# A hybrid convolution and sparse-attention layer on eight cores: query jobs between the quarters of the front, weights in blocks, two accumulators and three job banks

## The edit

Front: the query jobs of a quarter follow its four kc jobs; hT is written by ACT for even tiles and by DVE for odd ones; ACT's squares run further ahead. K and V of the first group become loop jobs, of which 16 parts run in the compression and the rest in the first four compressed steps; the branch gates come before the compression. Loop: accumulators alternate between two banks, job banks are three (5 to 7), and each selected unit has one compressed step of the next segment inside it. All weights lie in DRAM as blocks in the order in which they are loaded, one transfer each. The diff, cut to its core:

```diff
 def _plan_steps():
+    def compressed(seg, G, hl, acc):
+        nonlocal c
+        step(seg, "c", G, hl, (0,), True, True, acc)
+        c += 1
+    def add(seg, kind, G, hl, banks, nxt=None):
+        nonlocal w
+        acc = w % 2
         for pos, rs in enumerate(banks):
...
+            step(seg, kind, G, hl, rs, pos == 0, pos == len(banks) - 1, acc)
+            if nxt is not None and pos == (0 if len(banks) == 3 else 2):
+                compressed(seg, nxt, hl, 1 - acc)
+        w += 1
...
-            if G < 15:
-                for nxt in ((0, 1), (2,), (3,), ())[hl]:
-                    add(G, "c", G + 1, nxt, [(0,)])
 def _plan_jobs(segs):
-    by_seg = {-1: []}
-    by_seg[-1] += [("kc", p, tg) for tg in range(4) for p in range(4)]
-    by_seg[-1] += [("Q", tg, h) for tg in range(3) for h in range(2)]
-    by_seg[-1] += [(kind, 0, tg) for tg in range(4) for kind in "KV"]
+    by_seg = {-2: [], -1: [(kind, 0, tg) for tg in range(4) for kind in "KV"]}
+    for tg in range(4):
+        by_seg[-2] += [("kc", p, tg) for p in range(4)]
+        by_seg[-2] += [("Q", tg, h) for h in range(2)] if tg < 3 else []
...
-            slot = 2 + k % 4 if seg < 0 else 6 + (k - n_front) % 2
+            slot = 2 + k % 4 if seg == -2 else 5 + (k - n_front) % 3
     def pe_front():
         for tg in range(4):
...
-        for _ in dense:
-            pass
+            if tg < 3:
+                for _ in range(16):
+                    next(dense)
-    def pe_compress():
+    def pe_compress(dense):
+        pe_gates()
...
-        pe_gates()
+        for _ in range(8):
+            next(dense)
         second(7)
+        for _ in range(8):
+            next(dense)
     def pe_pv(s):
-        P, acc = Pbs[s.n % 4], PS[3 + s.unit % 3]
+        P, acc = Pbs[s.n % 4], PS[3 + s.acc]
     def pe_attention(dense):
-        dense = pe_dense(DENSE, 2)
-            if s.kind == "w" and s.first and s.hl == 0 and s.tg == 0:
-                tensor.wait_ge(s_k, 8 * (s.g + 1))
-                tensor.wait_ge(s_v, 4 * (s.g + 1))
+            if s.kind == "w" and s.first and s.hl == 0:
+                tensor.wait_ge(s_k, 8 * s.g + 2 * s.tg + 2)
+                tensor.wait_ge(s_v, 4 * s.g + s.tg + 1)
     def act_front():
...
+                if tg < 3 and q % 2 == 0:
+                    act_hT(4 * tg + 4 + q)
+                if 4 * tg + q + 7 < 16:
+                    act_square(4 * tg + q + 7)
+    def dve_hT(tt):
+        vector.wait_ge(s_xT, tt + 1)
+        vector.tensor_copy(hT[:, :, tt * 128:(tt + 1) * 128], psbf(1).rearrange("p (k t) -> p k t", k=8)).then_inc(s_hTo, 1)
     def load_wa(i):
+        gpsimd.dma_start(out=wa[i % 4][:, :, :], in_=dr["w_att"][i]).then_inc(l_wa[i % 4], 16)
     def pool_front():
-        load_wa(0)
-        load_wa(1)
+        gpsimd.wait_ge(l_x[0], 16)
+        for i in range(3):
+            load_wa(i)
...
+        load_wa(3)
+        load_conv(0)
-    pe_front(), pe_compress(), pe_attention(), pe_tail()
+    dense_parts = pe_dense(DENSE, 3)
+    pe_front(), pe_compress(dense_parts), pe_attention(dense_parts), pe_tail()
```

More of the change, by code:

```diff
@@ L19 @@
 HD = 64
-N_IN = 9776
 NEG = -30000.0
@@ L85 @@
                  "fimp": [128, 16, 32]}
-_IN_SHAPES = {"x": [T, D], "w_in": [D, N_IN], "nw_b": [128, D], "conv_wT": [128, 8, 3], "conv_bT": [128, 8],
-              "peT_k": [64, 64], "peT_v": [64, 64], "w1k": [2048, 128], "w1v": [2048, 128],
-              "w2k": [128, 64], "w2v": [128, 64], "wpa": [D, D], "wpb": [D, D], "wo": [D, D], "fnw_b": [128, D]}
+_IN_SHAPES = {"x": [T, D], "nw_b": [128, D], "conv_wT": [128, 8, 3], "conv_bT": [128, 8],
+              "w_att": [14, 128, 8, 256], "w_conv": [8, 4, 128, 8, 128], "w_tail": [4, 4, 128, 8, 256], "w_gn": [128, 8, 48],
+              "wo": [2, 128, 8, 512], "pe_k": [128, 16, 2], "pe_v": [128, 16, 2], "w1k": [128, 16, 128], "w1v": [128, 16, 128],
+              "w2k": [128, 64], "w2v": [128, 64], "fnw_b": [128, D]}
 NX = 10
-Step = namedtuple("Step", "n kind G g tg hl pieces width first last unit c w")
+Step = namedtuple("Step", "n kind G g tg hl pieces width first last c w acc before")
 Piece = namedtuple("Piece", "kt r lo hi off")
@@ L96, with step @@
 CONV_UNITS = [0, 2, 2, 3, 0, 2, 2, 3, 0, 2, 2, 3, 1, 3, 3, 4]
-O_CONV = {"h": O_HA, "c": O_C, "a": O_ZA, "b": O_B}
 CONV_KINDS = "hcab"
+WA_BLOCKS = ["KC", "VC", ("Q", 0), ("KV", 0), ("Z", 0)]
+for _g in range(1, NG):
+    WA_BLOCKS += [("KV", _g), ("Q", _g), ("Z", _g)]
 def _plan_steps():
-    segs, n, unit, c, w = {}, 0, 0, 0, 0
-    def add(seg, kind, G, hl, banks):
-        nonlocal n, unit, c, w
+    segs, n, c, w = {}, 0, 0, 0
+    held = {}
+    def step(seg, kind, G, hl, rs, first, last, acc):
+        nonlocal n
         tg = G % 4
-        for pos, rs in enumerate(banks):
[L110 to L122, removed]
+        pieces, off = [], 0
+        for r in rs:
+            lo, hi = (0, 3) if kind == "c" else (max(0, r), min(3, r + 4) if kind == "w" else 3)
+            pieces.append(Piece(4 * tg + r, r, lo, hi, off))
+            off += 128 * (hi - lo + 1)
+        segs.setdefault(seg, []).append(
+            Step(n, kind, G, G // 4, tg, hl, tuple(pieces), off, first, last, c, w, acc, held.get(acc) if first else None))
+        n += 1
+        if last:
+            held[acc] = (kind, c if kind == "c" else w)
+    def compressed(seg, G, hl, acc):
[5 more added lines that the diff above has]
+        acc = w % 2
+        for pos, rs in enumerate(banks):
+            step(seg, kind, G, hl, rs, pos == 0, pos == len(banks) - 1, acc)
+            if nxt is not None and pos == (0 if len(banks) == 3 else 2):
+                compressed(seg, nxt, hl, 1 - acc)
+        w += 1
     for hl in range(4):
-        add(-1, "c", 0, hl, [(0,)])
+        compressed(-1, 0, hl, hl % 2)
     for G in range(16):
@@ L130, in _plan_steps @@
         for hl in range(4):
-            add(G, "s", G, hl, [(r,) for r in range(-4 * tg, 1)] + [(1, 3), (2,)])
-            if G < 15:
-                for nxt in ((0, 1), (2,), (3,), ())[hl]:
-                    add(G, "c", G + 1, nxt, [(0,)])
+            add(G, "s", G, hl, [(r,) for r in range(-4 * tg, 1)] + [(1, 3), (2,)], G + 1 if G < 15 else None)
     return segs
@@ L176, in _plan_jobs @@
             given[-1] = total
[L177 to L180, removed]
+        quota += [g1 - g0 for g0, g1 in zip([0] + given, given)]
         done = 0
@@ L183, in _plan_jobs @@
             done += _parts(kind)
-            at = -1 if seg < 0 else steps[[x >= done for x in given].index(True)].n
-            n_front = len(by_seg[-1])
+            at = -1 if seg == -2 else steps[[x >= done for x in given].index(True)].n
+            n_front = len(by_seg[-2])
             k = len(out)
-            slot = 2 + k % 4 if seg < 0 else 6 + (k - n_front) % 2
+            slot = 2 + k % 4 if seg == -2 else 5 + (k - n_front) % 3
             out.append(Job(k, seg, kind, a, b, count.get(kind, 0), at, slot))
@@ L196 @@
 JOBS, QUOTA = _plan_jobs(SEGS)
-FRONT = [j for j in JOBS if j.seg < 0]
-DENSE = [j for j in JOBS if j.seg >= 0]
+FRONT = [j for j in JOBS if j.seg == -2]
+DENSE = [j for j in JOBS if j.seg > -2]
 JOB = {(j.kind, j.a, j.b): j for j in JOBS}
@@ L212, in build_nc @@
     ov = out_d.rearrange("(tt p) d -> tt p d", p=128)
-    wv = {n: dr[n].rearrange("(kt p) c -> p kt c", p=128) for n in ("w_in", "wpa", "wpb", "wo")}
     tensor, scalar, vector, gpsimd, sync = nc.tensor, nc.scalar, nc.vector, nc.gpsimd, nc.sync
@@ L343, in build_nc @@
     s_zero, s_cw = sem("zero_rows"), sem("conv_w_half")
-    s_ms, s_rt, s_rs, s_xn, s_xT, s_hT = [sem(n) for n in ("meansq", "rms", "rrms", "xn", "xT", "hT")]
+    s_ms, s_rt, s_rs, s_xn, s_xT, s_hTe, s_hTo = [sem(n) for n in ("meansq", "rms", "rrms", "xn", "xT", "hT_even", "hT_odd")]
     s_gn, s_gat = sem("gn_mm"), sem("gates")
@@ L357, in build_nc @@
     s_po, s_xadd, s_fs, s_fq, s_fr, s_fo = [sem(n) for n in ("out_mm", "resid", "fmeansq", "frms", "frrms", "fout")]
[L360 to L367, removed]
+    wa_at = {name: (i % 4, i // 4 + 1) for i, name in enumerate(WA_BLOCKS)}
     def wa_last_job(i):
-        name = wa_blocks[i]
+        name = WA_BLOCKS[i]
         if name == "KC":
@@ L391, in pe_transpose_x @@
         if tt >= 2:
-            tensor.wait_ge(s_hT, tt - 1)
+            tensor.wait_ge((s_hTe, s_hTo)[tt % 2], tt // 2)
         pv = psbf(tt % 2)
@@ L405, in pe_dense @@
                     tensor.wait_ge(s_kco, 2 * jobs[pos - ring].i + 2)
-            elif j.seg == 0 and pos < 2:
+            elif j.seg > -2 and pos < 3:
                 tensor.wait_ge(s_gat, 2)
@@ L413, in pe_dense @@
                     (slot, _), c0, tg = wa_at["Q", j.a // 4], 128 * j.b, j.a % 4
-                    tensor.wait_ge(l_wa[slot], 16 * wa_loads(wa_blocks.index(("Q", j.a // 4))))
+                    tensor.wait_ge(l_wa[slot], 16 * wa_at["Q", j.a // 4][1])
                 else:
                     (slot, _), c0, tg = wa_at["KV", j.a], 0, j.b
```

(160 more changed lines are left out.)

## The program it belongs to

```python
h = rmsnorm(x, norm_w)
h_a, b_a, c_a, z_a, q, k_c, v_c, k_s, v_s, k_w, v_w, g_nsa, z_b, g_mix = split(h @ w_in)
y_a = (b_a * causal_conv3(c_a * h_a) * silu(z_a)) @ w_proj_a
kc, vc = compress(k_c), compress(v_c)      # blocks of 32 tokens, stride 16: silu((blk + pe) @ w1) @ w2
o_c, p_c = softmax_attention(q, kc, vc)    # "c": compressed
blocks = top8(sum over a group's heads of p_c @ overlap)
o_s = attention(q, k_s, v_s, only those blocks)    # "s": selected
o_w = attention(q, k_w, v_w, last 512 tokens)      # "w": window
o_b = sum over c, s, w of sigmoid(g_nsa) * o
y_b = (o_b * silu(z_b)) @ w_proj_b
out = rmsnorm(x + (sigmoid(g0) * y_a + sigmoid(g1) * y_b) @ w_out)
```

## Baseline

| what | value |
|---|---|
| time, median of 3 runs | 1201.06 us (1200.64 to 1201.33) |
| time of the profiled execution | 1199.28 us |
| span of its slowest core (of the others) | 1198.2 us (1193.9 to 1197.9) |
| busy: PE, ACT, DVE, POOL | 93%, 60%, 46%, 27% |
| chain of waits, share of the span: PE, DMA, ACT | 80%, 5%, 5% |
| waits of PE before 120 us: L395 on s_xn of DVE, L419 on s_hT of ACT | 17.3 us in 4, 16.1 us in 4 |
| waits of PE from 885 us: the longest, L605 on s_xr of DVE | 4.2 us |
| software DMA queue: packets, MB, share of the engines' span | 88656, 27.42, 24.1% |
| hardware DMA queue: packets, MB, share of the engines' span | 28989, 46.95, 13.2% |

### Its profile

How to read it: one execution, slowest core, us unless ns; L and a number is a source line. 1 busy time by engine, 2 the same in 40 slices (tenths; PEclk the granted TensorE clock), 3 DMA queues, 4 the chain that set the end, 5 groups by cost and what they waited for, 6 DMA issues and landing times.

```text
span 1198.2 us, 28432 instructions; the slowest of 8 cores (1193.9 to 1198.2 us)
## 1 busy us (share of the span) xinstructions
PE 1116.8 (93%) x9864; PEld 649.3 (54%) x9864; DVE 551.5 (46%) x1196; ACT 714.5 (60%) x1336; POOL 321.7 (27%) x349
## 2 busy tenths in 40 slices
PE   2798899999999999999999999999989999999995
PEld 1347566665666665666666565566544444444442
DVE  2534555544456454455453546655432223434344
ACT  4862677777766777767777765677761113332432
POOL 3311152152361612174505056162226000000000
PEclk9899899999999999999999999999999999999997
DMA  9985330006210400452040009240039931241224
GB/s 234 188 89 54 30 36 21 6 21 59 43 33 25 39 24 6 45 64 26 21 53 9 11 20 139 35 46 20 10 108 185 178 85 36 71 141 36 71 71 158
DMA packets 117782, 76.18 MB, mean 64 GB/s; under 512 B 63117, under 2 KB 110989, under 8 KB 117645
## 3 DMA queue, kind: packets, MB, share of 16 engines
q0 software_dynamic: 88656, 27.42, 24.1%
q1 hardware_dynamic: 28989, 46.95, 13.2%
HBM read 84.98 MB, written 16.78 MB: 85 GB/s over the span
## 4 chain that ended last, share of the span: by engine, by line
PE 80%; DMA 5%; ACT 5%; issue 4%; DVE 4%; POOL 1%; SPq 1%; DVEq 0%; ACTq 0%; POOLq 0%
PE psb L466 18%; PE psb L631 14%; PE psb L542 14%; PE psb L419 9%; PE psb L568 8%; PE psb L440 4%; DMA s_wt<-wpa 4%; PE psb L605 4%; PE psb L428 2%; PE psb L545 2%; DMA s_xt<-x 1%; PE psb L532 1%; PE psb L562 1%; ACT s_Pb L729 1%; PE psb L547 1%
## 5 line engine op out<-in xcount | busy, mean ns | idle before, releaser
L729 ACT ACTIVATE s_Pb<-psb 128x512 bf16<-128x512 f32 (+1 forms) x864 | 461.6, 578 | 183.7 <-PE psb L545 99.0
L466 PE MATMUL psb<-s_hT,s_wc 128*128 128x512 bf16 x1024 | 263.5, 380 | 7.0 <-DVE s_Q L804 2.2
L568 PEld LDWEIGHTS psb<-s_V,s_Pb 128*128 128x128 bf16 x3296 | 196.3, 98 | 126.1 <-issue 16.4
L568 PE MATMUL psb<-s_V,s_Pb 128*128 128x65 bf16 x3296 | 241.2, 193 | 5.6 <-ACT s_Pb L729 4.0
L542 PE MATMUL psb<-s_Q,s_KS 128*128 128x512 bf16 (+3 forms) x640 | 207.3, 348 | 1.7 <-DVE s_Q L804 1.7
L1038 POOL TENSOR_TENSOR s_prod<-s_O_st,s_coef 128x768 f32<-128x768 f32 x64 | 96.0, 1501 | 324.9 <-DVE s_coef L903 324.9
L419 PE MATMUL psb<-s_hT,s_wa 128*128 128x512 bf16 x512 | 132.5, 395 | 17.4 <-ACT s_hT L659 16.1
L466 PEld LDWEIGHTS psb<-s_hT,s_wc 128*128 128x128 bf16 x1024 | 94.6, 98 | 94.8 <-issue 12.5
L631 PE MATMUL psb<-s_hT,s_wt 128*128 128x512 bf16 x512 | 123.9, 386 | 4.3 <-DVE s_O_st L892 2.2
L542 PE MATMUL psb<-s_Q,s_KW 96*128 96x512 bf16 x448 | 118.4, 302 | 2.5 <-DVE s_V L800 2.5
L892 DVE COPY s_O_st<-psb 128x260 f32<-128x260 f32 x128 | 54.5, 426 | 135.2 <-PE psb L568 127.3
(11 more groups left out here) (124 smaller groups left out, 1466.4 us busy)
## 6 DMA issues: line engine op xcount, KB each, us to landing
s_xt<-x SPq DMA_DIRECT2D x16, 512.0 KB, 17.9
s_wc<-w_in POOLq DMA_DIRECT2D x32, 256.0 KB, 9.5
s_xr<-x SPq DMA_DIRECT2D x16, 512.0 KB, 5.3
out<-s_os SPq DMA_DIRECT2D x16, 512.0 KB, 3.8
s_wa<-w_in POOLq DMA_DIRECT2D x10, 512.0 KB, 9.1
scr_a<-s_oas SPq DMA_DIRECT2D x32, 128.0 KB, 1.8
scr_b<-s_obs SPq DMA_DIRECT2D x16, 256.0 KB, 2.2
s_wt<-w_in POOLq DMA_DIRECT2D x8, 512.0 KB, 22.3
```

The lines of the kernel that those rows point to most:

```text
L466: mm = tensor.matmul(bank[:, :], wc[s][:, k, :], hT[:, k, tcols(j.b)], start=(k == 0), stop=(k == 7))
L568: mm = tensor.matmul(acc[:, i * 65:(i + 1) * 65], P[:, at:at + 128], V2s[s.g % 2][:, p.kt, vb, :], start=(s.first and p.off == 0 and i == ...
L729: scalar.activation(P[:, 0:s.width], bank[:, 0:s.width], AF.Exp).then_inc(s_exp, 1)
```

## Measured

About level: a run takes 0.41% less time than it did.

The changed kernel takes 1195.87 us (median) against 1200.82 us before, a ratio of 0.9959 with a 95% interval of 0.9944 to 0.9974: about 5 us faster, where 26 us were forecast. The profiled execution took 1195.69 us, its slowest core 1194.6 us.

What follows compares the result with a forecast made beforehand. Up to about 120 us TensorE was taken to wait on ScalarE; in the attention loop TensorE was busy 194.47 of 200 us. Front, loop and tail summed as 1201 - 22 - 3 - 1 = 1175 us, range 1161 to 1188.

Steps and rivals of the forecast that it cites:

- The front: Stretch up to about 120 us, before the attention loop: query jobs, shorter quarters, key/value jobs and earlier tiles save 22 us.
- The six query jobs and shorter quarters: Front: query jobs leave their place behind the fourth quarter, saving 10.4 us; quarters of 13 us save another 5 us.
- an earlier start: Front: weights in blocks let the first tiles come perhaps 1 us sooner.
- The key and value jobs among compression and compressed scores: Front: moved jobs fill gaps and keep the clock of 0.66 at 120 to 130 up, some 6 us.
- The loop: Attention loop: 4 us gained, less 1 us for waits on the two accumulators, so 3 us saved.
- The first term: Attention loop: a third job bank has little to win with TensorE busy 194.47 of 200 us; 4 us taken there.
- The second term: Attention loop: waits on the two accumulators cost 1 us.
- The way to the other side: Loop: VectorE evacuating 60 compressed steps stalls half a microsecond each, besides late masks; over 30 us, about 1206; slower 0.07.
- The tail: After the attention loop: its work stays, its waits for transfers are worth about 1 us.

## Afterwards

### Why the prediction was wrong

The forecast was 1175 us, 26 us faster; the kernel took 1195.87 us, 5 us faster. The main cause: the change does save 15.2 us up to the first window score of the attention loop, but gives most of it back. Two accumulators passed a wait of VectorE for GpSimd on to TensorE, which cost 11.2 us in three short segments of the loop, while the other segments became 6.9 us shorter. Segment 0 grew by 3.9 us. The tail of the core that ends last grew by 3 us; there TensorE waits for the first tile of the convolution branch (ta). With GpSimd's wait removed by a third staging buffer, and the tail's weight blocks held back until ta has landed, the kernel took 1178.12 us.

The front was put at 22 us by its end. It gave 15.2 us at the first window score and 11.3 us at the end of segment 0. Its terms:

- The six query jobs and shorter quarters, 10.4 + 5 us, with 1 us from an earlier start: the last matmul of these 22 front jobs starts at 75.2 instead of 87.9 us (medians over the cores), so 12.7 of 16.4 us. The miss is the first quarter. It begins 2.4 us earlier (24.2 instead of 26.6 us), but the second begins at 42.9 instead of 42.1 us. The forecast put every quarter at 13 us; this one takes 18.7 us on average, the next two 13.5 and 12.2 us. In the chain of waits it ends behind VectorE's copies into hT (the transposed tokens) and its evacuations of keys and values, and goes back to a token tile: the sixth lands at 27.8 instead of 23.9 us (medians), and on core 1 the third weight block is now loaded from 8.6 us on, where it was loaded from 27.8 us on. Neither VectorE's order nor that of the loads was tried, so the cause of this miss stays open.
- The key and value jobs among compression and compressed scores, 6 us from filled gaps and a clock that stays up: undoing that alone, on the kernel with the staging buffer and the held blocks, ended segment 0 3.9 us later. The gain is real and a third smaller than forecast. Part of it goes with the clock: from 100 to 140 us the granted clock was 0.91 to 1.00 with the jobs joined and 0.83 to 0.91 without. On the slowest core it did not rise over the kernel before: 0.91 in that stretch in both.
- What the forecast left out: these jobs put three evacuations of 0.7 us each per compressed step into VectorE's queue, between the chains that free the accumulators. TensorE then waits for accumulators at the first window steps, 2.4 us on average, and segment 0 takes 34.2 instead of 30.3 us from its first window score. With the keys evacuated by ScalarE that came to 31.6 us, with 1.3 us of such waits, and segment 0 ended 2.1 us sooner. The rest of the 3.9 us is not explained; the clock is not the difference, since on the slowest core it is at 1.2 GHz for 6.8 us there before and after.

The loop was put at 4 us gained by the third job bank and 1 us lost by two accumulators. The first term is borne out by the waits: TensorE waited 9.5 us for job banks to be evacuated before (slowest core), and not at all with three. The bank alone was not tried; with GpSimd's wait removed, segments 1 to 15 take 732.4 us, against 736.6 us with three accumulators, two job banks and the old order, so the three together gain 4.2 us. The second term was mis-sized: with GpSimd's wait the same segments take 743.6 us, 11.2 us more, and TensorE's waits for accumulators come to 14.5 us on the slowest core, where they were 0.9 us. The step that failed was to read the accumulator's release as VectorE's own work. Its chain of copy, maximum, reciprocal and product takes some 1.2 us; but its first instruction writes a staging buffer that GpSimd must have read, GpSimd takes 14 us for that behind each segment, and in segments 4, 8 and 12, which lasted 27 to 34 us before, VectorE came to that point 4.5 to 6.45 us too early. The old order placed the first compressed step behind the whole first selected unit and had a third accumulator, so a late evacuation held nobody up.

The way to the other side that was named, stalls of 0.5 us at each of the 60 compressed steps, had the right bank and the wrong releaser and spread: the stalls on that release are three, of 3.5, 3.4 and 1.6 us, in the three short segments, and the clock fell with each of them (0.94, 0.89 and 0.91 in the windows, where it was 1.00, 1.00 and 0.95). Nine more, 6.0 us in all, lie before the compressed steps' own products, which wait for an output to leave the other accumulator.

The tail was put at 1 us gained. The core that ends last has one 3 us longer, 308.8 against 306.0 us before, although the mean over the cores fell from 304.3 to 303.7 us. The blocks take a ninth of the packets and GpSimd issues nine of them in 4.83 us instead of 8, right behind ta, whose landing takes 12.4 us on the slowest core and 7.7 us on one that came 3 us sooner. The Trainium skill says of this ("DMA: Bandwidth & Descriptors", section "Issuing engines are not separate DMA queues") that transfers issued by the scalar, sync and gpsimd engines run on the same 16 DMA engines and interleave. The trace agrees: with the blocks held behind ta, and nothing else altered, ta landed in 6.7 to 8.4 us, and the kernel took 1188.25 us. A lead of 3 us into the tail thus became 12.7 us at its end. Of the 10.2 us between these two cores' tails, 3.9 us are TensorE's wait for ta (4.9 against 1.0 us), and TensorE's clock accounts for most of the rest: 0.86 on the slow core over 50 us, 1.00 on the other. That the quicker issue made this worse is argued and not shown: before, the cores already waited 0.5 to 3.9 us for ta, and no run put the slower blocks back. Whether a core's own blocks or those of other cores do it stays open too: on two cores that issued their blocks 2.4 us behind ta it landed in 6.9 and 13.2 us, so a core's own timing is not all of it.

### What to carry to other kernels

Before an accumulator, a bank or a buffer is taken away, follow its release to the end: the evacuating instruction has waits of its own, and whatever they wait for, on any engine, now stands in TensorE's way. Look for the cost in the shortest stage, not in the average one; here three of sixteen segments held the 11.2 us. A transfer issued behind an urgent load can delay it, so look at what is in flight when it is issued, and on the slowest core rather than on the average.

### What was not expected of the hardware

Cores that run the same program drew apart in the tail: as changed, their loops ended within 3.5 us of each other (882.3 to 885.8 us) and their spans within 13 us (1181.5 to 1194.6 us), with the four cores that came last waiting 4.1 to 5.6 us for one load that the others waited 0 to 1.7 us for. The granted clock from 880 to 940 us was 0.89 to 0.91 on those four and 0.94 to 1.00 on the others. Before, the waits for that load were 0.5 to 3.9 us and the spans 4 us apart. With a wait that keeps the weight blocks behind that load, the spans were 7 us apart (1179.0 to 1186.0 us).
